# The sixteen value units of a layer issued two by two

## The edit

In the kernel before every even unit stands apart from the next odd one, with quarters and steps of the mixers between them. Now each even unit stands directly in front of the next odd unit; the odd units keep their places in the list of calls. The text of `value_unit` and of everything else is the same. Its core, with the places that the prediction speaks of:

```diff
                 quarter(13, 0, 0)
                 transpose_probs(0)
                 quarter(13, 0, 1)
-                value_unit(0)
                 quarter(13, 1, 0)
                 quarter(13, 1, 1)
                 transpose_probs(1)
+                value_unit(0)
                 value_unit(1)
                 quarter(14, 0, 0)
                 quarter(14, 0, 1)
-                value_unit(2)
                 ret_inner(0)
                 quarter(14, 1, 0)
                 quarter(14, 1, 1)
+                value_unit(2)
                 value_unit(3)
                 ret_state_read(0)
                 ...
                 ret_state_read(3)
-                value_unit(8)
                 quarter(17, 0, 1)
                 ret_outputs(3)
+                value_unit(8)
                 value_unit(9)
                 quarter(17, 1, 0)
                 ret_states(3)
                 quarter(17, 1, 1)
-                value_unit(10)
                 prompt_scores(0)
                 quarter(18, 0, 0)
                 quarter(18, 0, 1)
                 group_mean()
+                value_unit(10)
                 value_unit(11)
                 quarter(18, 1, 0)
                 values_transposed(0)
                 quarter(18, 1, 1)
-                value_unit(12)
                 group_var()
                 quarter(19, 0, 0)
                 prompt_probs(0)
                 quarter(19, 0, 1)
+                value_unit(12)
                 value_unit(13)
```

More of the change, by code:

```diff
@@ L1157, in _ @@
                 ret_states(0)
-                value_unit(4)
                 quarter(15, 0, 1)
@@ L1162, in _ @@
                 ret_inner(2)
+                value_unit(4)
                 value_unit(5)
@@ L1167, in _ @@
                 quarter(16, 0, 0)
-                value_unit(6)
                 quarter(16, 0, 1)
@@ L1172, in _ @@
                 ret_inner(3)
+                value_unit(6)
                 value_unit(7)
@@ L1204, in _ @@
                 quarter(19, 1, 1)
-                value_unit(14)
                 quarter(20, 0, 0)
                 quarter(20, 0, 1)
+                value_unit(14)
                 value_unit(15)
```

## The program it belongs to

```python
def moba_sample(q, k_new, v_new, cache_k_l, cache_v_l, page_table):
    k_past = cache_k_l[page_table].reshape(Bd, past, H, Dh)
    v_past = cache_v_l[page_table].reshape(Bd, past, H, Dh)
    ...
    return moba_core(q, pos, kb, vb, kmean)   # scores, top blocks, softmax, p @ v
```

## Baseline

| | |
|---|---|
| median of 3 runs | 1515.66 us (1511.58 to 1519.48) |
| the profiled execution | 1512.67 us |
| its span in the trace | 1511.0 us |
| PE busy | 1488.8 us, 99% |
| DVE, ACT, POOL busy | 834.6, 663.2, 143.7 us |
| chain that ended last | PE 89%, ACT 4%, DVE 3%, DMA 2% |
| read from memory | 275.04 MB, 187 GB/s over the span |

### One profiled run, no edit

The page is one execution under the profiler, slowest core; times in us unless marked ns, Lnnn a source line. Parts: engine busy times, 40 slices in busy tenths (PEclk is TensorE's granted clock), DMA queues, the critical chain, the costliest instruction groups (busy, mean ns, idle before and its releaser), DMA issues.

```text
span 1511.0 us, 28947 instructions
## 1 busy us (share of the span) xinstructions
PE 1488.8 (99%) x11981; PEld 1406.1 (93%) x11981; DVE 834.6 (55%) x946; ACT 663.2 (44%) x695; POOL 143.7 (10%) x269
## 2 busy tenths in 40 slices
PE   8999999999999999999999999999999999999998
PEld 7999999998768999999999999999987789999998
DVE  5555545455437665554465554555563566655543
ACT  5444335434326454443264443463342554544432
POOL 1000000242322000000000000003323300000000
PEclk9999999999999999999999999999999999999999
DMA  8555555686887545554545545547769836555452
GB/s 286 163 160 164 164 158 167 212 278 212 279 258 238 182 145 164 165 167 154 179 147 163 165 160 172 170 158 224 260 224 305 286 109 201 158 161 161 157 174 87
DMA packets 240914, 284.71 MB, mean 188 GB/s; under 512 B 8080, under 2 KB 223440, under 8 KB 240688
## 3 DMA queue, kind: packets, MB, share of 16 engines
q1 hardware_dynamic: 219120, 212.48, 44.0%
q0 software_dynamic: 21216, 69.49, 13.9%
q10 hardware_dynamic: 480, 1.36, 0.2%
HBM read 275.04 MB, written 8.26 MB: 187 GB/s over the span
## 4 chain that ended last, share of the span: by engine, by line
PE 89%; ACT 4%; DVE 3%; DMA 2%; issue 1%; ACTq 0%; POOLq 0%; POOL 0%
PE ps L763 26%; PE ps L765 25%; PE ps L764 25%; PE ps L921 3%; PE ps L1004 2%; PE ps L931 2%; ACT w_hi L500 2%; DVE w_lo L1285 2%; PE ps L906 1%; DMA out<-attn_s 1%; PE ps L1070 1%; DMA kv<-in_cache_k 0%; PE ps L911 0%; DMA attn_s<-in_state_ret 0%; DMA gain_rows<-in_g_k 0%
## 5 line engine op out<-in xcount | busy, mean ns | idle before, releaser
L763 PE MATMUL ps<-h_hi,w_hi 128*128 128x288 f32 x2112 | 638.0, 302 | 4.0 <-DVE w_lo L1285 2.5
L764 PE MATMUL ps<-h_hi,w_lo 128*128 128x288 f32 x2112 | 623.6, 295 | 0.0
L765 PE MATMUL ps<-h_lo,w_hi 128*128 128x288 f32 x2112 | 621.8, 294 | 0.0
L1285 DVE TENSOR_TENSOR w_lo<-raw,w_hi 128x2048 fp32r<-128x2048 f32 (+2 forms) x204 | 441.8, 2166 | 275.4 <-ACT w_hi L500 275.4
L500 ACT ACTIVATE w_hi<-raw 128x2048 fp32r<-128x2048 f32 (+2 forms) x204 | 370.0, 1814 | 379.9 <-PE ps L765 376.0
L763 PEld LDWEIGHTS ps<-h_hi,w_hi 128*128 128x128 f32 x2112 | 396.7, 188 | 25.9 <-issue 20.3
L764 PEld LDWEIGHTS ps<-h_hi,w_lo 128*128 128x128 f32 x2112 | 397.5, 188 | 0.6
L765 PEld LDWEIGHTS ps<-h_lo,w_hi 128*128 128x128 f32 x2112 | 398.0, 188 | 0.0
L765 PE MATMUL ps<-arena,w_hi 128*128 128x288 f32 x704 | 208.8, 297 | 0.0
L763 PE MATMUL ps<-arena,w_hi 128*128 128x288 f32 x704 | 208.5, 296 | 0.0
L764 PE MATMUL ps<-arena,w_lo 128*128 128x288 f32 x704 | 205.7, 292 | 0.0
(11 more groups left out here) (208 smaller groups left out, 1329.8 us busy)
## 6 DMA issues: line engine op xcount, KB each, us to landing
raw<-in_w_ffn SPq DMA_DIRECT2D x104, 1024.0 KB, 5.3
raw<-in_w_in SPq DMA_DIRECT2D x44, 1024.0 KB, 6.5
kv<-in_cache_k POOLq DMA_DIRECT2D x128, 256.0 KB, 3.6
kv<-in_cache_v POOLq DMA_DIRECT2D x128, 256.0 KB, 4.3
raw<-in_w_ffn SPq DMA_DIRECT2D x32, 896.0 KB, 4.6
raw<-in_w_o SPq DMA_DIRECT2D x8, 1024.0 KB, 5.4
attn_s<-in_state_ret SPq DMA_DIRECT2D x8, 512.0 KB, 7.9
out<-attn_s SPq DMA_DIRECT2D x8, 512.0 KB, 4.1
```

The source lines that it names most:

```text
L763: pe.matmul(out, w, x, start=start, stop=False)
L764: pe.matmul(out, wl, x, start=False, stop=False)
L765: return pe.matmul(out, w, xl, start=False, stop=stop)
L1285: dve.tensor_tensor(w_lo[:, at, 0:n], raw[:, at, 0:n], w_hi[:, k % 2, 0:n].bitcast(F32), ALU.subtract)\
```

## Measured

The edit cost 0.57% of the run time.

The changed kernel took 1522.41 us (median of 6 runs, 1520.2 to 1524.31), the kernel before 1511.69 (6 runs beside it, 1510.04 to 1519.48). The ratio is 1.0057, interval 1.0036 to 1.0078: slower by about half a per cent, where 1515.0 and a range up to 1521.0 had been predicted. The profiled execution took 1522.13 us against 1512.67 before, 9.5 more.

The account below looks back on a forecast made before the run. PE, busy 99% of the span, was taken as the bound. The terms -3.2 + 1.6 + 1.8 + 1.9 - 3.0 gave -0.9 us, 1511.8 profiled and 1514.8 as median; 1515 was predicted, range 1509.5 to 1521.

Parts of the forecast that it names:

- What bounds the kernel: Whole kernel: PE is busy 99% of the span; other engines' time counts only where PE waits for it.
- Part 1: Value units on PE: a unit directly following another takes 0.87 instead of 1.00; -3.2 us over both layers.
- Parts 2 and 4: Moving units 0 and 12 exposes waits at transpose_probs(1) for DVE, +0.8 per layer, and prompt_probs(0) for ACT, +0.95.
- Part 3 at unit 3: Unit 3's pages are issued later and land after 4.1 us, so PE waits: net +0.9 us per layer.
- the closing paragraph of part 3: Other pairs' odd units: last page issued 8.06 after pair start, landed by 12.2, in time; nothing booked.
- Part 5: Layer 1, load of state(3): PE's 1.36 us wait and the clock drop behind it vanish, -3.0 us.
- B: Pair 2, both layers: unit 3's pages land late and PE's clock falls behind the wait; 1524 us, chance 0.10.
- C: Clock drop at pair 2 without late pages, or state(3) keeping its stall and drop; 1518 us, chance 0.17.
- A: The forecast: small gains and small new waits cancel; 1514.8 us, own range 1510 to 1519, chance 0.60.

Follow-up runs that it names:

- b_noload: The kernel before with no value pages loaded and no waits for them: 1509.71 us, ratio 0.997 to the kernel before.
- a_noload: The changed kernel with no value pages loaded and no waits for them: 1508.24 us, ratio 0.9953 to the kernel before.
- b_pp_14: The kernel before with POOL reading a pair's page numbers ahead and only unit 14 moved next to unit 15: 1512.33 us, ratio 0.9989 to the kernel before.
- a_pool_pairs: The changed kernel with POOL reading a pair's eight page numbers before issuing its loads: 1514.28 us, ratio 0.9996 to the kernel before.
- a_half_bytes: The changed kernel with value pages of 128 KB instead of 256, same number of loads: 1510.88 us, ratio 0.9971 to the kernel before.
- a_again: The changed kernel run once more without edit: 1520.92 us, ratio 1.0043 to the kernel before.
- b_pool_pairs: The kernel before with POOL reading a pair's eight page numbers before issuing its loads: 1512.02 us, ratio 0.9977 to the kernel before.
- a_0_12_back: The changed kernel with units 0 and 12 at their old places, six pairs left: 1516.28 us, ratio 1.0009 to the kernel before.
- a_pp_0_12: The changed kernel with page numbers read ahead per pair and units 0 and 12 at their old places: 1521.18 us, ratio 1.0039 to the kernel before.
- a_pp_half: The changed kernel with page numbers read ahead per pair and value pages of half the columns: 1508.4 us, ratio 0.9959 to the kernel before.

## Afterwards

### Why the prediction was wrong

**What bounds the kernel** was right: PE's work is the same, and every microsecond lost is one in which it stands or runs at the lower clock.

**Part 1, adjacency, right in the unit, too high at one place.** A pair takes 1.86 and a single unit 1.00, so the second unit costs 0.86 (0.87 taken). The saving of 0.32 at the units with projections on both sides holds at unit 6: from ret_inner(2) to ret_inner(3), 13.94 in b_noload and 13.63 in a_noload. At unit 14 it is 0.1 (17.90 and 17.78 without loads, and b_pp_14 the same). What gives the other 0.2 back there I did not find. Over all units the saving is 1.46 per layer (the two covers' waits of 1.64 less the 0.18 that the order costs), 1.6 taken. Not more than 0.4 us of the total hangs on it.

**Parts 2 and 4, right.** L987 waits 0.62 and L1105 1.02, in both layers (0.8 and 0.95 forecast). Without page loads the sum of parts 1, 2 and 4 is 0.18 per layer, forecast 0.15.

**Part 3 at unit 3, right.** The stretch over pair 2 (ret_inner(0) to ret_inner(1)) is 8.39 and 8.48 us after and 6.60 without loads, so the pages cost 1.79 and 1.88; before, they cost 6.66 - 5.85 = 0.81 and 6.51 - 5.85 = 0.66. Net 0.98 and 1.22 where 0.9 was forecast. The last page landed in 4.1 us, the value that I had taken.

**The step that failed is the closing paragraph of part 3,** "The other pairs: [...] even with 4.1 to land that is 12.2 [...] I book nothing". Pairs are counted from 1, so that pair 2 is units 2 and 3. Taken as the same stretches after minus those without loads, in layer 1: unit 7 1.1 (from ret_inner(3) to ret_outputs(3) 2.00 more, 0.91 of it for state(3)), unit 11 1.64 (7.23 against 5.59), the last pair 0.49 (18.27 against 17.78). In layer 2: the fifth pair 0.22, the last pair 2.40 (20.18 against 17.78). Together 5.8 us, booked at 0.

The time of issue was nearly right: unit 7's last page went out 8.4 us after the start of pair 3, unit 11's 9.1 after pair 5's (with a gap of 1.06 on POOL ahead of 452.82), 8.06 forecast. The landing was not: I took one number, 4.1, for the twelve other odd units of the two layers, with 7.1 and a longest of 7.6 in my own rows. With 7.1 the sum is 15.2 and with 7.6 and the gap 16.7, against the 14.5 to 15 that the paragraph gives for pairs 2 and 3: the slack was negative at the upper end there too, not at the last pair alone. The last pair of layer 2 missed by both: its last page went out at 1226.84, 8.8 after the start of the pair before (1218.05), and took 6.1 to land; 12.3 after that start unit 15 wanted it. For unit 3 I had given both bounds; for the other pairs only the middle.

The landings of the stage as a whole hardly changed. This is the line of the kernel before, layer 1, for the units 2 to 15, where the changed kernel has 2.8, 4.4 and 9.3:
```profile
DMA to landing us min/median/max: 2.8/4.4/8.0
```
What changed is which pages land late. The last pages of units 7, 9, 11, 13 and 15 landed in 3.8 to 6.1 us before (both layers, median 4.2) and in 4.9 to 7.7 after (median 6.3). So 4.1 was a fair reading of the old order, carried over to a new one in which those pages stand at the end of a row of eight. Before, the pages that took 7 to 8 us in layer 1 belonged to units 3, 5 and 12, and the view of waits had no row for the value pages.

a_pool_pairs (numbers ahead: page waits gone but at unit 3), a_half_bytes (landing shorter, median 3.0 for 4.4: page waits gone but for 1.1 us) and a_noload (no pages: 5.9 and 4.6 us off the two stages) agree on this cause, and each takes a different part of the chain away. The places above are those of one execution: a_again has no wait at unit 7 and a longer one at the last pair of layer 2 (3.0).

**Part 5, state(3), half right.** The clock drop was gone: the window after shows 1.00:
```profile
437.00:445.00 8.00, 7.09 (x54) 5.29 (x53) 3.88 (x3) 1.41 (x4) 0.57 (x2) 1.00 1.01 344
```
But 0.91 of the 1.36 us wait stayed. (In a_again state(3) came in time, and PE waited for state(1) instead, in both layers.) From ret_inner(3) to ret_outputs(3) the kernel before took 16.30 with loads and 13.30 without, 3.0 as I had read; after, 14.13 and 12.13, of which unit 7 has 1.1 and state(3) 0.9. The reason given was right for the store and overlooked the load: with unit 8's pages behind it the store of state(1) landed in 6.1 us instead of 7.8, but these pages and those of unit 9 (issued from 430.75 to 437.61) now stood beside the load of state(3), from 432.33, which took 7.5 us to land instead of 5.6, and 9.7 and 10.0 where that burst was made denser. With half the bytes per page (a_half_bytes) it is 4.0. The link is not tight: a_again shows 4.9 with the bursts of the changed kernel, b_pool_pairs 4.0.

**The account.** In the stages, after minus before is 0.18 for the order in each layer, plus 5.9 and 4.6 of waits for pages and state now, minus 3.8 and 0.8 of such waits and their clock drop before: 2.3 and 4.0, 6.3 us together, where -0.9 was forecast. The page waits not booked (5.8) and the wait of state(3) that stayed (0.9) are 6.7, which brings -0.9 to 5.8.

**The other 3.1 us of the profiled difference** lie before the first value stage, where the two programs are identical. Windows at the start, first of the kernel before, then of the changed one:
```profile
16.00:24.00 8.00, 7.41 (x47) 6.55 (x46) 7.93 (x13) 5.03 (x8) 2.68 (x5) 1.00 1.07 366
```
```profile
16.00:24.00 8.00, 8.00 (x27) 6.27 (x27) 7.00 (x11) 5.04 (x8) 2.64 (x5) 0.58 1.07 367
```
The clock stood at its lower level for 10 us there in the changed kernel, in a_again, a_half_bytes and b_pp_14, for 7 us in a_pool_pairs, b_pool_pairs, a_0_12_back and a_pp_0_12, and not at all in the kernel before, a_noload, b_noload and a_pp_half. The start of the first stage follows from that alone: it lies at 378.4 to 378.8 us in the four profiles without such a stretch, at 380.4 to 380.6 in the four with 7 us, and at 381.8 to 382.1 in the four with 10. Edits of the kernel before are in each group, so the stretch comes with the execution and not with the change.

Nor does the clock carry the result. The mean granted clock of every execution is on record: on the chip of a_again it is 0.997 for the kernel before (35 executions) and 0.998 for the changed one (12). The five executions of a_again with 1.000 took 1515.87 to 1520.46 us, the ten of the kernel before with 1.000, on three chips, 1508.18 to 1513.62. The kernel before spreads over 15 to 19 us on one chip, a_noload, b_noload and a_pp_half over 2.4, 3.5 and 2.2, so most of the spread comes with the traffic of the full pages too; the medians, not the single profiles, carry the verdict. Open stay the reason why the clock is low at the start of some executions, and what decides which pair is late in one.

Of the rivals, B and C had named the clock and late pages, at pair 2 alone. Pair 2 behaved as in A, with no drop behind it. What happened, moderate waits at the later pairs, was in none of them. B's 1524 lies nearest to the measured 1522.4, but by chance: neither its wait of 4.6 us nor its drop of the clock came.

### What to carry to other kernels

When an edit moves consumers of prefetched buffers together, their loads go out together too. Work out the slack of every load in the new order, at the longest landing that the trace shows and not at the median, since the order also decides which loads land late, and count the issuing engine's own work between two loads. A unit that sits alone in odd places of a tuned order may be there as cover for another engine, or to keep the distance between a slot's release and its next use; and what adjacency saves on PE (0.1 to 0.3 us per unit here) is less than one late page costs.

### What the runs showed of the hardware

- Issuing four dynamic page loads takes POOL 2.30 us, and reading their four numbers another 2.25 to 2.27: half of POOL's time for a unit's loads goes into the numbers.
- A page of 256 KB landed between 2.8 and 9.3 us after its issue in one stage, 128 KB between 2.2 and 7.0. The fit cited in the prediction (the Trainium skill, "DMA: Bandwidth & Descriptors", section Anatomy of one DMA, an estimated 2.6 us for 256 KB) is below even the least of the 256 KB landings, 2.8.
- The same 512 KB load of state(3) in layer 1 landed in 4.0 us with no value pages in flight, 5.6 in the kernel before, 4.9 and 7.5 in two executions of the changed one, and 9.7 and 10.0 in two kernels whose eight pages are issued back to back. State(1), as large, took 10.4 and 14.3 in layer 1 of the two executions of the changed one, and 6.5 in a_noload.
- A wait of 4.45 us for data was followed by PE at its lower clock for 6.8 us in a_pool_pairs, while waits of 0.6 to 1.6 in the changed kernel and one of 2.2 in a_again had none behind them, where the 1.36 of the kernel before had one. The length of one wait alone does not tell.
